# A decoder layer on eight cores: two modulation vectors computed by TensorE straight from the weight chunks

## The chip, the cores and the metric

The kernel runs on the eight cores of one Trainium2 chip. Each core has TensorE (PE, matrix products into PSUM), VectorE (DVE), ScalarE (ACT), GpSimd (POOL), SyncE (SP, here only the issuer of transfers) and its share of DMA engines. Two cores share one batch element: each computes half of its rows, the blocks of 128 dealt out in turn, and no core waits for another. The metric is the time on the device of the slowest core, in microseconds.

## The reference

One layer, with x of (4, 8192, 1024), a condition c of (4, 1024) and single-precision inputs:

```python
c_act = silu(c)
mod = c_act @ w_ada + b_ada                       # (B, 6D)
sh1, sc1, g1, sh2, sc2, g2 = split(mod, 6)
h = x * (1 + sc1) + sh1
q, k, v, z = split(h @ w_in, ...)                 # 512, 512, 512, 1024 columns
a = rms_norm(differential causal attention(q, k, v))
g_out = spatial gating of gelu(z) in chunks of 128 rows
x = layer_norm(ALPHA * x + (1 + g1) * (concat(a, g_out) @ w_out))
h = x * (1 + sc2) + sh2
x = layer_norm(ALPHA * x + (1 + g2) * ((silu(h @ w_gate) * (h @ w_up)) @ w_down))
```

What matters here is the second line: for each core's batch element it is a row of 1024 times a 1024x6144 matrix. Its first two parts, sh1 and sc1, are needed before the first row of x can be projected.

## The kernel before

`work_order()` writes one list of steps by hand, `ORDER`, and every engine's program walks it and does its own share of each step; semaphores tie them. The list begins with the modulation parts 0 and 1 (`mod_steps(0)`, `mod_steps(1)`), then the projections of the first two slots of 512 own and 512 partner rows (`first_slots()`), then attention with the other projections and modulation parts 2 to 5 woven in, then the output projection and the feed-forward stage, slot by slot.

The w_ada matrix lies in memory as 48 chunks of 128x1024 f32 (512 KB), eight for a part; chunk `kc` of a part holds the rows that belong to column `kc` of the condition's tile `cact` (128x8, after SiLU). The first 16 chunks use eight buffers, `wide[0..7]`: four in the big tile R (`wch`), two are the later PT tiles, two the later QT tiles. In the rows of the trace they are read as R, PT and QT.

One part goes like this. Step `mc` (eight times): DVE multiplies the chunk, 128x1024, by the condition's value of each partition and adds it to `acc` (lines 1044 and 1047). Step `mb`: DVE adds the bias to row 0 of `acc` (L1054). For parts 0 and 1 step `mt` follows: TensorE sums `acc` over its partitions into a column form with eight matmuls, a 128x128 block of `acc` as the stationary operand and a column of ones as the moving one (L842), and DVE adds 0 or 1 and puts the 128x8 result into `cols` (L1065). Parts 2 to 5 end in step `mf` instead, which gives a row on all partitions (L834, L1060).

Then DVE modulates the first tile of x, eight pieces of 128x512 (step `x`, L1098, bf16 into `hT`), and TensorE projects it: keys (`k`, L851), values (`v`, L858), queries (`q`, L865), and the gating's inputs (`zv` L872, `zu` L879). Their weights come as ten f32 loads of 1 MB (`wi_load`, L597) into two buffers, and ScalarE casts each to bf16 (L940).

SP issues the transfers in the order of the list, so a load stands behind every load before it: chunks 0 to 7, the two biases (L631), chunks 8 to 15, each when DVE has used the chunk that lay in its buffer (L587, through `mod_used`), then w_in 0 and 1 and the first x tile (L592), then x pieces of the second tile, each when the piece in its buffer is modulated (`x_mod`), then w_in 2 and 3, and so on.

Of the kernel before, what the change touches and what calls it, by code (L numbers as in the profile page):

```python
# [7 lines left out]
F32 = mybir.dt.float32  # L8
BF16 = mybir.dt.bfloat16
AF = mybir.ActivationFunctionType  # L10
ALU = mybir.AluOpType
# [32 lines left out]
def after(eng, sem, count):  # L44

    if count > 0:
        eng.wait_ge(sem, count)
# [48 lines left out]
def mod_steps(i):  # L96
    return ([("mc", i, kc) for kc in range(8)] + [("mb", i)]
            + ([("mf", i, 0), ("mf", i, 1)] if PARTS[i] >= 2 else [("mt", i)]))
# [287 lines left out]
def build_nc():  # L386
# [6 lines left out]
    w_ada = din("w_ada", [48 * 128, D])  # L393
    b_ada = din("b_ada", [1, 6 * D])
    w_in = din("w_in", [10 * 128, 2048])
    lam4 = din("lam4", [4, 64])
# [34 lines left out]
    with ExitStack() as st:  # L431
# [13 lines left out]
        subg = T("subg", [128, 128], F32)  # L445
        cols = T("cols", [128, 2, 8], F32)
        pbias = T("pbias_t", [128, 8], F32)
        small = T("small", [128, 64], F32)
# [68 lines left out]
            sem("ld_" + s) for s in ("ccol", "pbias", "lam", "subg", "sg", "wsp")]  # L517
        ws_masked = sem("ws_masked")
        all_rdy = sem("all_rdy")
        lam_sum, lam_exp, lam_rdy, silu_c = sem("lam_sum"), sem("lam_exp"), sem("lam_rdy"), sem("silu_c")  # L520
# [59 lines left out]
        def sp_program(e):  # L580
# [3 lines left out]
            def chunk_load(q):  # L584
                b, _, old = chunk_buf(q)
                after(e, mod_used, old + 1)
                e.dma_start(out=wide[b], in_=w_ada[q * 128:(q + 1) * 128, :]).then_inc(wch_ld[b], 16)  # L587
# [40 lines left out]
            for q in range(8):  # L628
                chunk_load(q)
            for i in range(2):  # L630
                e.dma_start(out=brow[i][0:1, :], in_=b_ada[0:1, PARTS[i] * 1024:PARTS[i] * 1024 + 1024]).then_inc(brow_ld[i], 16)  # L631
            n_mst = 0
# [3 lines left out]
            for step in ORDER:  # L636
                kind = step[0]
                if kind == "mc":
# [11 lines left out]
                    if step[2] == 0 and i > 1:  # L650
                        e.wait_ge(mod_acc, i - 1)
                        e.dma_start(out=brow[i % 2][0:1, :], in_=b_ada[0:1, PARTS[i] * 1024:PARTS[i] * 1024 + 1024]).then_inc(brow_ld[i % 2], 16)
# [53 lines left out]
                elif kind == "rows":  # L706
                    e.wait_ge(mod_acc, 6)
                    e.dma_start(out=g1, in_=bcast(ln1_g)).then_inc(rows_ld, 16)
# [45 lines left out]
        def pe_program(e):  # L754
# [31 lines left out]
            def values(n):  # L786
# [16 lines left out]
                ins.then_inc(pv_done, 1)  # L803

            n_a, n_d = 0, 0
            for step in ORDER:
                kind = step[0]
                key, begins, ends = group_key(step)
                if key is not None:
                    bk = ps[BANK[key]]  # L810
                    if begins:
                        bank_free(e, key)
# [18 lines left out]
                if kind == "mf":  # L831
                    i, half = step[1], step[2]
                    e.wait_ge(mod_acc, i + 1)
                    ins = e.matmul(out=bk, lhsT=ones_t[:, :], rhs=acc[:, half * 512:(half + 1) * 512], start=True, stop=True)  # L834
# [4 lines left out]
                elif kind == "mt":  # L839
                    e.wait_ge(mod_acc, step[1] + 1)  # L840
                    for kc in range(8):
                        ins = e.matmul(out=bk[:, kc:kc + 1], lhsT=acc[:, kc * 128:(kc + 1) * 128], rhs=ones_t[:, 0:1],  # L842
                                       start=(kc == 0), stop=True, skip_group_check=True)
                elif kind == "k":
# [181 lines left out]
        def dve_program(e):  # L1026
# [6 lines left out]
            for step in ORDER:  # L1033
                kind = step[0]
                key, begins, ends = group_key(step)
                if kind == "mc":
                    i, kc = step[1:]
# [3 lines left out]
                    if kc == 0:  # L1041
                        if i > 0:
                            group_done(e, ("mf", i - 1, 1) if PARTS[i - 1] >= 2 else ("mt", i - 1))
                        e.tensor_scalar(out=acc, in0=wide[b], scalar1=cact[:, 0:1], scalar2=None, op0=ALU.mult).then_inc(mod_used, 1)
                    else:
                        e.wait_ge(mod_used, n_used)
                        e.scalar_tensor_tensor(out=acc, in0=wide[b], scalar=cact[:, kc:kc + 1], in1=acc,  # L1047
                                               op0=ALU.mult, op1=ALU.add).then_inc(mod_used, 1)
                    n_used += 1
                elif kind == "mb":  # L1050
                    i = step[1]
                    e.wait_ge(brow_ld[i % 2], 16 * (i // 2 + 1))
                    e.wait_ge(mod_used, n_used)
# [8 lines left out]
                elif kind == "mt":  # L1062
                    i = step[1]
                    group_done(e, key)
                    e.tensor_scalar(out=cols[:, PARTS[i], :], in0=ps[BANK[key]][:, 0:8], scalar1=float(PARTS[i]),  # L1065
                                    scalar2=None, op0=ALU.add).then_inc(fev_d, 1)
                elif kind == "lam":
# [319 lines left out]
def make_in_maps(inp):  # L1387
# [3 lines left out]
    shared = {  # L1391
        "w_ada": chunks_of(sq("w_ada")), "b_ada": sq("b_ada").reshape(1, -1), "w_in": halves_of(tiles_of(sq("w_in"), 512)),
        "lam4": np.ascontiguousarray(np.stack([sq("lambda_q1"), sq("lambda_k1"), sq("lambda_q2"), sq("lambda_k2")], 0)),
# [37 lines left out]
```

## Time and profile before

| | us |
|---|---|
| median of three runs | 2532.87 |
| lowest, highest | 2527.84, 2536.95 |
| the profiled execution, slowest core's time | 2527.66 |
| its span, core 5, from the first to the last instruction | 2526.1 |
| TensorE busy in the span | 2340.2 (93%) |
| VectorE busy in the span | 1354.1 (54%) |

The profile is of one execution. Its span is that of core 5, the slowest; times in the rows below are microseconds from the start of that core's span, durations likewise unless marked ns. A busy share over the whole span is a mean over stages with different limits; the stage that the change touches is the first 45 us.

### The profile page before, as it was taken

How to read it: one execution, taken by the hardware profiler on the slowest of the kernel's cores; microseconds unless marked ns; L12 is line 12 of the kernel's file. 1: busy time of each engine (PE TensorE's matmuls, PEld its weight loads, DVE VectorE, ACT ScalarE, POOL GpSimd, SP SyncE). 2: the span in 40 equal slices, each digit the busy share in tenths (PEclk: the TensorE clock that was granted, in tenths of full speed). 3: DMA queues.
4: the chain of work that ended last, by engine and by line, in shares of the span. 5: the costliest groups of instructions: out<-in, count | busy, mean ns of one | idle time of the engine just before them, and what ended most of it. 6: DMA issues, size and time to landing. Idle time of an engine off the chain costs nothing.

```text
span 2526.1 us, 55420 instructions; the slowest of 8 cores (2494.6 to 2526.1 us)
## 1 busy us (share of the span) xinstructions
PE 2340.2 (93%) x20024; PEld 1305.1 (52%) x20024; DVE 1354.1 (54%) x2639; ACT 1264.5 (50%) x1417; POOL 448.4 (18%) x379
## 2 busy tenths in 40 slices
PE   3678899799998699999999999999999999999897
PEld 2234455455554455555555555555555555555343
DVE  5276785655656534654555464445536444453765
ACT  1224456455565465456556655555655565455010
POOL 0031231321422111013002101200210130013040
PEclk9889999999999899999999999999999999999999
DMA  9856999979737845565565656566564756446452
GB/s 284 260 154 144 211 217 226 220 180 223 197 100 234 193 153 166 166 186 182 190 183 172 232 163 185 185 199 179 164 227 155 197 168 215 153 164 192 155 183 95
DMA packets 228305, 470.85 MB, mean 186 GB/s; under 512 B 82886, under 2 KB 100038, under 8 KB 208332
## 3 DMA queue, kind: packets, MB, share of 16 engines
q1 hardware_dynamic: 144524, 287.31, 37.3%
q10 hardware_dynamic: 73728, 135.30, 18.7%
q0 software_dynamic: 9792, 44.70, 8.4%
q8 instruction: 171, 2.80, 0.5%
q14 instruction: 90, 0.74, 0.1%
HBM read 428.05 MB, written 65.54 MB: 195 GB/s over the span
## 4 chain that ended last, share of the span: by engine, by line
PE 75%; DVE 11%; DMA 7%; issue 4%; ACT 2%; SPq 1%; DVEq 0%; ACTq 0%; POOL 0%; POOLq 0%
PE pst L912 24%; PE pst L799 18%; PE pst L923 10%; PE pst L780 10%; PE pst L901 3%; PE pst L851 2%; PE pst L879 2%; DMA R<-w_in 2%; DMA R<-xT 2%; DMA R<-w_ada 2%; PE pst L865 1%; PE pst L858 1%; PE pst L872 1%; DVE R L1047 1%; PE pst L771 1%
## 5 line engine op out<-in xcount | busy, mean ns | idle before, releaser
L969 ACT ACTIVATE PT<-pst 128x1024 bf16<-128x1024 f32 x1088 | 1053.6, 1022 | 706.8 <-PE pst L780 705.7
L912 PE MATMUL pst<-S,R 128*128 128x512 bf16 x2816 | 650.4, 379 | 16.4 <-DMA S<-R 12.4
L799 PE MATMUL pst<-Vr,PT 128*128 128x129 bf16 x8448 | 582.8, 222 | 42.2 <-DVE Ocp L1155 37.3
L799 PEld LDWEIGHTS pst<-Vr,PT 128*128 128x128 bf16 x8448 | 488.5, 98 | 159.1 <-issue 158.9
L912 PEld LDWEIGHTS pst<-S,R 128*128 128x128 bf16 x2816 | 265.2, 98 | 292.0 <-issue 20.3
L780 PE MATMUL pst<-QT,Kr 64*128 64x256 bf16 x4352 | 337.6, 273 | 8.9 <-ACT PT L969 7.9
L923 PE MATMUL pst<-R 128*128 128x512 bf16 x1408 | 322.1, 379 | 5.5 <-DMA R<-wd_b 3.4
L1240 DVE SCALAR_TENSOR_TENSOR R<-R,pst 128x512 f32<-128x512 f32 x176 | 120.8, 686 | 321.8 <-ACT R L1023 321.2
L780 PEld LDWEIGHTS pst<-QT,Kr 64*128 64x128 bf16 x4352 | 167.9, 94 | 232.2 <-issue 211.6
L1023 ACT ACTIVATE R<-pst 128x512 f32<-128x512 f32 x176 | 105.1, 597 | 267.3 <-PE pst L912 261.3
L1248 DVE SCALAR_TENSOR_TENSOR R<-R,pst 128x512 bf16<-128x512 f32 x176 | 120.9, 687 | 195.7 <-PE pst L912 194.7
L1328 POOL TENSOR_TENSOR small<-small 128x2 f32<-128x2 f32 x64 | 50.8, 793 | 978.4 <-DVE small L1175 978.2
L923 PEld LDWEIGHTS pst<-R 128*128 128x128 bf16 x1408 | 133.0, 98 | 147.9 <-issue 7.4
L1334 POOL TENSOR_TENSOR lnt<-lnt,small 128x1 f32<-128x1 f32 x64 | 64.3, 1005 | 679.0 <-DVE lnt L1209 679.0
L1254 DVE TENSOR_TENSOR R<-pst,Grow 128x512 f32<-128x512 f32 x64 | 44.2, 691 | 196.6 <-PE pst L923 196.1
L851 PE MATMUL pst<-R 128*128 128x512 bf16 x512 | 127.9, 392 | 11.4 <-DVE R L1098 10.0
L858 PE MATMUL pst<-R 128*128 128x512 bf16 x512 | 124.6, 388 | 8.9 <-DVE R L1113 6.2
L901 PE MATMUL pst<-R 128*128 128x512 bf16 x512 | 119.8, 381 | 7.8 <-DVE R L1142 5.5
L1105 DVE CAST R<-pst 128x512 bf16<-128x512 f32 x36 | 24.8, 690 | 111.1 <-PE pst L851 111.1
L851 PEld LDWEIGHTS pst<-R 128*128 128x128 bf16 x512 | 48.6, 99 | 68.4 <-issue 25.9
L1354 POOL TENSOR_TENSOR R<-R 128x1024 f32<-128x1024 f32 x32 | 80.2, 2505 | 4.6
L858 PEld LDWEIGHTS pst<-R 128*128 128x128 bf16 x512 | 48.6, 100 | 61.1 <-issue 17.2
(114 smaller groups left out, 1915.3 us busy)
## 6 DMA issues: line engine op xcount, KB each, us to landing
Vr<-Vs ACTq DMA_DIRECT2D x256, 260.0 KB, 5.0
Kr<-KTs ACTq DMA_DIRECT2D x256, 256.0 KB, 4.6
R<-wg_b SPq DMA_DIRECT2D x40, 1024.0 KB, 6.4
R<-wu_b SPq DMA_DIRECT2D x40, 1024.0 KB, 7.3
R<-xT SPq DMA_DIRECT2D x128, 256.0 KB, 15.0
R<-wd_b SPq DMA_DIRECT2D x32, 1024.0 KB, 6.8
R<-w_ada SPq DMA_DIRECT2D x40, 512.0 KB, 14.3
R<-wo_b SPq DMA_DIRECT2D x16, 1024.0 KB, 7.1
```

Of the source, the lines that this page charges most:

```text
L780: ins = e.matmul(out=ps[2 * (g % 2) + m][:, t * 256:t * 256 + 256], lhsT=Kr[r][64 * m:64 * m + 64, kt * 128:kt * 128 + 128], rhs=QT[j % 2] ...
L799: ins = e.matmul(out=Oacc(m, tb), lhsT=PT[n % 2][:, pair, m, t, tb * 128:(tb + 1) * 128], rhs=Vr[r][:, (starts[pair] + t) % 8, 0:129], sta ...
L851: ins = e.matmul(out=bk, lhsT=W[1][:, kc, h * 128:(h + 1) * 128], rhs=hT[t][:, kc, :], start=(kc == 0), stop=(kc == 7))
L858: ins = e.matmul(out=bk, lhsT=hT[t][:, kc, tb * 128:(tb + 1) * 128], rhs=W[2][:, kc, :], start=(kc == 0), stop=(kc == 7))
L901: ins = e.matmul(out=bk, lhsT=mixT[:, c, tb * 128:(tb + 1) * 128], rhs=tile_of("wo", j, dh)[:, c, :], start=(c == 0), stop=(c == 7))
L912: ins = e.matmul(out=bk, lhsT=tile_of(wk, j, fg)[:, kc, fl * 128:(fl + 1) * 128], rhs=hT2[:, kc, :], start=(kc == 0), stop=(kc == 7))
L923: ins = e.matmul(out=bk, lhsT=actT[:, fc, tb * 128:(tb + 1) * 128], rhs=tile_of("wd", j, dh, part)[:, kk, :], start=(fc == 0), stop=(fc == ...
L969: e.activation(out=dst, in_=src, func=AF.Exp, scale=0.125).then_inc(p_rdy, 1)
L1023: e.activation(out=th[fc % 2], in_=ps[BANK[key]], func=AF.Tanh, scale=0.5).then_inc(th_rdy, 1)
L1240: e.scalar_tensor_tensor(out=gs[fc % 2], in0=th[fc % 2], scalar=1.0, in1=ps[BANK[key]], op0=ALU.add, op1=ALU.mult).then_inc(fev_d, 1)
L1248: e.scalar_tensor_tensor(out=actT[:, fc, :], in0=gs[fc % 2], scalar=0.5, in1=ps[BANK[key]], op0=ALU.mult, op1=ALU.mult).then_inc(fev_d, 1)
L1354: e.tensor_tensor(out=buf, in0=buf, in1=L1B, op=ALU.add).then_inc(xp_rdy, 1)
```

## The change

Parts 0 and 1 of the modulation no longer go through DVE. For each chunk TensorE runs eight matmuls: the stationary operand is a 128x128 f32 block of the chunk, as it was loaded, and the moving operand is one column of `cact`. The products of the eight chunks add up in one PSUM bank, in columns 0 to 7, so the result of a part stands there in column form. DVE then adds 0 or 1 and the bias, which is loaded once in column form (`b_col`, 128x16), in one operation. Buffers are given free by TensorE (`mod_pe`, or the finished group for the last chunk of a part). Parts 2 to 5 are computed as before, with their counts of `mod_used` and `mod_acc` moved by two parts.

```diff
 def mod_steps(i):
-    return ([("mc", i, kc) for kc in range(8)] + [("mb", i)]
+    return ([("mc", i, kc) for kc in range(8)] + ([("mb", i)] if i > 1 else [])
             + ([("mf", i, 0), ("mf", i, 1)] if PARTS[i] >= 2 else [("mt", i)]))
...
             def chunk_load(q):
                 b, _, old = chunk_buf(q)
-                after(e, mod_used, old + 1)
+                if old >= 16:
+                    e.wait_ge(mod_used, old - 15)
+                elif old >= 0 and old % 8 == 7:
+                    group_done(e, ("mt", old // 8))
+                elif old >= 0:
+                    e.wait_ge(mod_pe, 7 * (old // 8) + old % 8 + 1)
...
-            for i in range(2):
-                e.dma_start(out=brow[i][0:1, :], in_=b_ada[0:1, PARTS[i] * 1024:PARTS[i] * 1024 + 1024]).then_inc(brow_ld[i], 16)
+            e.dma_start(out=bcol[:, :], in_=b_col).then_inc(ld_bcol, 16)
...
+            def mod_chunk(i, kc):
+                b, turn, _ = chunk_buf(8 * i + kc)
+                e.wait_ge(wch_ld[b], 16 * turn)
+                for n in range(8):
+                    ins = e.matmul(out=ps[BANK[("mt", i)]][:, n:n + 1], lhsT=wide[b][:, n * 128:(n + 1) * 128], rhs=cact[:, kc:kc + 1],
+                                   start=(kc == 0 and n == 0), stop=(kc == 7), skip_group_check=True)
+                return ins
+
+            e.wait_ge(silu_c, 1)
             n_a, n_d = 0, 0
             for step in ORDER:
                 kind = step[0]
                 key, begins, ends = group_key(step)
+                if kind == "mc" and step[1] < 2 and step[2] < 7:
+                    mod_chunk(step[1], step[2]).then_inc(mod_pe, 1)
...
                 elif kind == "mt":
-                    e.wait_ge(mod_acc, step[1] + 1)
-                    for kc in range(8):
-                        ins = e.matmul(out=bk[:, kc:kc + 1], lhsT=acc[:, kc * 128:(kc + 1) * 128], rhs=ones_t[:, 0:1],
-                                       start=(kc == 0), stop=True, skip_group_check=True)
+                    ins = mod_chunk(step[1], 7)
...
-                if kind == "mc":
+                if kind == "mc" and step[1] > 1:
...
-                    e.tensor_scalar(out=cols[:, PARTS[i], :], in0=ps[BANK[key]][:, 0:8], scalar1=float(PARTS[i]),
-                                    scalar2=None, op0=ALU.add).then_inc(fev_d, 1)
+                    e.wait_ge(ld_bcol, 16)
+                    e.scalar_tensor_tensor(out=cols[:, i, :], in0=ps[BANK[key]][:, 0:8], scalar=float(i), in1=bcol[:, 8 * i:8 * i + 8],
+                                           op0=ALU.add, op1=ALU.add).then_inc(fev_d, 1)
```

TensorE's row at the start of the program, before: two groups with ones, then the key projection.

```order
L842 MATMUL pst<-ones_t,R 128x1 [waits mod_acc]
L842 MATMUL pst<-ones_t,R 128x1 x7
L842 MATMUL pst<-ones_t,R 128x1 [waits mod_acc]
L842 MATMUL pst<-ones_t,R 128x1 x7
L851 MATMUL pst<-R 128x512 [waits wi_rdy,x_mod]
```

The same place after the change (`small` is the tile that holds `cact`; the first chunks of part 0 are shown, and the other twelve follow in the same form).

```order
L816 MATMUL pst<-small,R 128x1 [waits silu_c,wch_ld0]
L816 MATMUL pst<-small,R 128x1 x7
L816 MATMUL pst<-small,R 128x1 [waits wch_ld1]
L816 MATMUL pst<-small,R 128x1 x7
L816 MATMUL pst<-small,R 128x1 [waits wch_ld2]
L816 MATMUL pst<-small,R 128x1 x7
L816 MATMUL pst<-small,R 128x1 [waits wch_ld3]
L816 MATMUL pst<-small,R 128x1 x7
```

The 16 matmuls ahead of the key projection have become 128, and each chunk's first waits for the chunk's load instead of for DVE.

SP's row at the same place, before: the second eight chunks and what stands behind them.

```order
L587 DMA R<-w_ada 128x1024 [waits mod_used] x4
L587 DMA PT<-w_ada 128x1024 [waits mod_used] x2
L587 DMA QT<-w_ada 128x1024 [waits mod_used] x2
L597 DMA R<-w_in 128x2048 x2
L592 DMA R<-xT 128x512 x8
```

And after.

```order
L595 DMA R<-w_ada 128x1024 [waits mod_pe] x4
L595 DMA PT<-w_ada 128x1024 [waits mod_pe] x2
L595 DMA QT<-w_ada 128x1024 [waits mod_pe]
L595 DMA QT<-w_ada 128x1024 [waits f_mm]
L605 DMA R<-w_in 128x2048 x2
L600 DMA R<-xT 128x512 x8
```

The order is kept; the loads wait for TensorE in place of DVE, the last of them for the finished part 0, and w_in and x stand behind it.

## Rows read from the trace of the kernel before

**Rows 1.** The page: its head, busy time by engine, the ending chain by engine.

```profile
span 2526.1 us, 55420 instructions; the slowest of 8 cores (2494.6 to 2526.1 us)
PE 2340.2 (93%) x20024; PEld 1305.1 (52%) x20024; DVE 1354.1 (54%) x2639; ACT 1264.5 (50%) x1417; POOL 448.4 (18%) x379
...
PE 75%; DVE 11%; DMA 7%; issue 4%; ACT 2%; SPq 1%; DVEq 0%; ACTq 0%; POOL 0%; POOLq 0%
```

**Rows 2.** Stretches, core 5: length, busy by engine, clock, DMA share, GB/s.

```profile
20.00:40.00 20.00, 4.75 (x22) 4.72 (x23) 13.50 (x12) 3.33 (x2) 0.00 (x0) 1.00 0.98 324
...
7.00:41.00 34.00, 5.75 (x27) 5.72 (x27) 22.07 (x19) 3.82 (x2) 0.00 (x0) 1.00 0.98 318
...
43.50:44.50 1.00, 1.00 (x3) 0.27 (x3) 1.00 (x3) 0.00 (x0) 0.00 (x0) 1.00 0.46 121
```

**Rows 3.** Instructions in time, core 5: start, us, what, idle before and releaser.

```profile
7.75 0.75 DVE L1044 TENSOR_SCALAR R<-R,small 128x1024 f32<-128x1024 f32 x1 [5.09 <-DMA R<-w_ada]
9.06 1.28 DVE L1047 SCALAR_TENSOR_TENSOR R<-R,small 128x1024 f32<-128x1024 f32 x1 [0.56 <-DMA R<-w_ada]
...
21.27 1.21 DVE L1054 TENSOR_TENSOR R<-R 1x1024 f32<-1x1024 f32 x1
...
22.63 3.54 PE L842 MATMUL pst<-ones_t,R 128*128 128x1 f32 x16 [22.63 <-DVE R L1054]
...
37.43 1.21 DVE L1054 TENSOR_TENSOR R<-R 1x1024 f32<-1x1024 f32 x1
...
38.79 3.55 PE L842 MATMUL pst<-ones_t,R 128*128 128x1 f32 x16 [12.62 <-DVE R L1054]
...
42.45 0.17 DVE L1065 TENSOR_SCALAR cols<-pst 128x8 f32<-128x8 f32 x1 [3.80 <-PE pst L842]
42.79 3.74 DVE L1098 TENSOR_SCALAR R<-R,cols 128x512 bf16<-128x512 f32 x8 [0.18 <-DVE cols L1065]
...
43.48 11.02 PE L851 MATMUL pst<-R 128*128 128x512 bf16 x38 [1.14 <-DVE R L1098]
```

**Rows 4.** Line 842, core 5: count, duration in ns (min/median/max), first and last start.

```profile
L842 PEld LDWEIGHTS pst<-ones_t,R x32: 286/333/338, 22.6 to 41.9; 128*128 128x128 f32 x32
L842 PE MATMUL pst<-ones_t,R x32: 342/352/353, 22.6 to 42.0; 128*128 128x1 f32 x32
```

**Rows 5.** SP's issues and ScalarE's casts in time; time to landing of w_ada.

```profile
21.62 1.01 SPq L597 DMA_DIRECT2D R<-w_in  x2
...
47.14 1.32 SPq L597 DMA_DIRECT2D R<-w_in  x2
...
35.97 1.91 ACT L940 ACTIVATE R<-R 128x2048 bf16<-128x2048 f32 x1 [30.86 <-DMA R<-w_in]
38.58 1.91 ACT L940 ACTIVATE R<-R 128x2048 bf16<-128x2048 f32 x1 [0.70 <-DMA R<-w_in]
...
R<-w_ada SPq DMA_DIRECT2D x40, 512.0 KB, 14.3
```

**Rows 6.** Waits in the first 145 us, core 5: total us, times, longest.

```profile
PE pst L872 <- ACT R L1002: 9.8, 1, 9.8
...
PE pst L879 <- ACT R L940: 6.3, 1, 6.3
...
PE pst L858 <- ACT R L940: 2.8, 1, 2.8
```

**Rows 7.** TensorE's pace: stretches, weight loads in time (core 5), line 842 (core 0).

```profile
46.50:47.50 1.00, 1.00 (x4) 1.00 0.92 277
...
66.00:67.00 1.00, 1.00 (x4) 0.50 1.01 219
...
47.91 0.15 PEld L851 LDWEIGHTS pst<-R 128*128 128x128 bf16 x1 [0.28 <-issue]
48.34 0.76 PEld L851 LDWEIGHTS pst<-R 128*128 128x128 bf16 x4 [0.28 <-issue]
...
L842 PE MATMUL pst<-ones_t,R x16: 344/352/353, 38.6 to 41.8; 128*128 128x1 f32 x16
```

More of the change, by code:

```diff
@@ L394, in build_nc @@
     b_ada = din("b_ada", [1, 6 * D])
+    b_col = din("b_col", [128, 16])
     w_in = din("w_in", [10 * 128, 2048])
@@ L446, in build_nc @@
         cols = T("cols", [128, 2, 8], F32)
+        bcol = T("bcol", [128, 16], F32)
         pbias = T("pbias_t", [128, 8], F32)
@@ L518, in build_nc @@
         ws_masked = sem("ws_masked")
+        mod_pe, ld_bcol = sem("mod_pe"), sem("ld_bcol")
         all_rdy = sem("all_rdy")
@@ L650, in sp_program @@
                     if step[2] == 0 and i > 1:
-                        e.wait_ge(mod_acc, i - 1)
+                        after(e, mod_acc, i - 3)
                         e.dma_start(out=brow[i % 2][0:1, :], in_=b_ada[0:1, PARTS[i] * 1024:PARTS[i] * 1024 + 1024]).then_inc(brow_ld[i % 2], 16)
@@ L706, in sp_program @@
                 elif kind == "rows":
-                    e.wait_ge(mod_acc, 6)
+                    e.wait_ge(mod_acc, 4)
                     e.dma_start(out=g1, in_=bcast(ln1_g)).then_inc(rows_ld, 16)
@@ L832, in pe_program @@
                     i, half = step[1], step[2]
-                    e.wait_ge(mod_acc, i + 1)
+                    e.wait_ge(mod_acc, i - 1)
                     ins = e.matmul(out=bk, lhsT=ones_t[:, :], rhs=acc[:, half * 512:(half + 1) * 512], start=True, stop=True)
@@ L1041, in dve_program @@
                     if kc == 0:
-                        if i > 0:
-                            group_done(e, ("mf", i - 1, 1) if PARTS[i - 1] >= 2 else ("mt", i - 1))
+                        if i > 2:
+                            group_done(e, ("mf", i - 1, 1))
                         e.tensor_scalar(out=acc, in0=wide[b], scalar1=cact[:, 0:1], scalar2=None, op0=ALU.mult).then_inc(mod_used, 1)
@@ L1051, in dve_program @@
                     i = step[1]
-                    e.wait_ge(brow_ld[i % 2], 16 * (i // 2 + 1))
+                    e.wait_ge(brow_ld[i % 2], 16 * (i // 2))
                     e.wait_ge(mod_used, n_used)
@@ L1391, in make_in_maps @@
     shared = {
-        "w_ada": chunks_of(sq("w_ada")), "b_ada": sq("b_ada").reshape(1, -1), "w_in": halves_of(tiles_of(sq("w_in"), 512)),
+        "w_ada": chunks_of(sq("w_ada")), "b_ada": sq("b_ada").reshape(1, -1),
+        "b_col": np.ascontiguousarray(sq("b_ada").reshape(-1)[0:2 * D].reshape(16, 128).T), "w_in": halves_of(tiles_of(sq("w_in"), 512)),
         "lam4": np.ascontiguousarray(np.stack([sq("lambda_q1"), sq("lambda_k1"), sq("lambda_q2"), sq("lambda_k2")], 0)),
```

## The prediction, made before the changed kernel was run

> **What bounds the kernel now.** I read the views in this order: the page's busy shares, then stretches of the start, then the start in order of time, then what TensorE waited for there. Over the span TensorE (PE) is busy 93%, VectorE (DVE) 54%, and TensorE has three quarters of the chain that ended last [rows 1]. So the kernel as a whole is bound by TensorE, and its share says nothing of the start: in the stretch from 20 to 40 us TensorE works 4.75 us and DVE 13.50, with the DMA engines at 0.98 of their share [rows 2], and TensorE has done nothing before 22.63 [rows 3]. Who sets the end of that stretch is read in order of time [rows 3]. Chunk 0 of w_ada is there at 7.75; DVE's eight operations and the bias follow at the pace of the chunks and end at 22.48; TensorE turns the sum into a column until 26.17; DVE then does part 1 and ends it at 38.64; TensorE again until 42.34; the eight modulations of x start at 42.79, and the first projection at 43.48. Nothing of the rest can begin before 42.79, so the start is a chain w_ada, DVE, TensorE, DVE, and whatever moves 42.79 moves everything behind it. From 43.48 on, TensorE is the engine that counts, apart from waits for w_in up to 121 us.
>
> **What the change removes.** Sixteen sums of 128x1024 on DVE (0.75 us for the first of a part, 1.28 us for each of the other seven, 9.7 us a part), two bias additions of 1.21 us, and two groups of eight matmuls with ones (3.54 and 3.55 us) [rows 3]. The two 4 KB bias loads become one small load; SP issues it in the same place and it lands in the shadow of the chunks. ScalarE and GpSimd keep their rows. DVE's new operation on the column has the same 128x8 shape as the old one, 0.17 us [rows 3]; I cost the added bias operand at nothing. All of DVE's sums lay on the chain, except where they waited for chunks.
>
> **What it adds.** For each of 16 chunks TensorE runs eight matmuls of one column, each with a 128x128 f32 block of the chunk as its stationary operand: 128 matmuls. The trace has this very shape. The old group with ones is eight such matmuls, and the trace shows them as 16 weight loads and 16 matmuls, all of 128x128 f32 and 128x1 [rows 3, 4]: two of each per instruction of the program. The 16 passes take 3.54 us from the start of the first to the end of the last, and the last alone 0.35 us, so a pass starts every (3.54 - 0.35) / 15 = 0.213 us. Eight instructions cost 16 x 0.213 = 3.40 us in a running stream, and 16 chunks 256 x 0.213 = 54.5 us. That is more than the 19.4 us of DVE's sums and 7.1 us of column groups which it replaces, even with the DMA waits between them.
>
> The chunks come fast enough. DVE found the first two at 7.75 and 9.06 and was through with eight by 21.27 [rows 3], 1.7 us a chunk; TensorE would want one every 3.4 us: 7.8, 11.2, 14.6, 18.0. A buffer is free when TensorE is through with it, so chunk 8 is asked for at 11.2 and wanted at 35. The tightest is chunk 15, asked for when part 0 is done, at 7.8 + 27.2 = 35, and wanted at 7.8 + 15 x 3.4 = 58.8: 24 us of cover, against a median of 14.3 us to landing [rows 5].
>
> So TensorE is done at 7.8 + 54.5 + 0.35 = 62.7, and the step from its end to the first modulation, 42.79 - 42.34 = 0.45 us [rows 3], is kept: modulations start at 63.1 in place of 42.79, **20.3 us later**. The upper bound: if each chunk's wait breaks the stream, a chunk costs the isolated group, 3.54 us, plus some 0.1 us, the gap seen from TensorE's end to the next engine's start (42.34 to 42.45). 16 x 3.64 = 58.2 us, hence 24 us later. The waits are for semaphores already raised, so the value lies near the lower end; I take 21.
>
> **What is moved behind it.** SP issues in one row: the loads of w_in 0 and 1 and of the first x tile stand behind the load of chunk 15, so they go out at 35 instead of 21.62 [rows 5]. There are 4 MB of them behind a half-MB chunk. At the 318 GB/s of the loaded stretch [rows 2] that is 15 us, with two casts of 1.91 us: ready by about 54, nine us before they are wanted. If TensorE's stream took half as long that cover would be gone, and w_in would be the bound (the first rival). DVE has nothing to do in its new idle time: its next instruction is the column's. TensorE's row has the projections behind the stream, and nothing else that could fill it.
>
> **Is the 21 us got back later?** After the start TensorE waits for casts of w_in, 2.8 + 6.3 us, and 9.8 us for ScalarE's copies, which stand behind a cast [rows 6]. Loads that came early during the longer start could shorten these. But w_in 2 was issued at 47.14 and its buffer had been free since 37.88 (cast of w_in 0, 35.97 + 1.91): what held it was its place in SP's row, behind x loads that wait for modulations [rows 5]. It stays tied to them and moves with them. Nor was the DMA behind at that point: 0.46 busy in the us after 43.5 [rows 2]. The state of queues and buffers at the first modulation is thus the same before and after, and I expect a plain shift.
>
> **The clock.** The price rests on TensorE's clock. In the clock column the start reads 1.00, but the pace says otherwise: four 512-column matmuls fall into the us from 46.5, and the same count into the one from 66 with a granted clock of 0.50; the weight loads at 47.91 and 48.34 are 0.43 us apart, and the four from 48.34 on take 0.76 us together [rows 7]. So the first stage runs at the 1.2 GHz level though the column shows no record of it, and a pass of 0.213 us is at that level too. It stayed there through both groups with ones, 3.5 us each of unbroken passes, and through the first matmuls behind them; it rose near 48.4, after almost 5 us of 512-column matmuls. Core 0's second group tells the same, 0.352 us a matmul to its last [rows 7]. A stream of one-column passes, as the trace shows it, has not raised the clock; but none in the trace lasts 55 us.
>
> The Trainium skill, page "TensorE: Matmul & The Clock Gate", Part 1, The HAM clock gate, says that sustained activity of the engine releases it to full rate. By that rule the long stream would run mostly at 2.4 GHz; it is the first rival. The same page's section on LDWEIGHTS prices a load by its columns at the lower clock rate, 107 ns for 128; with one load per instruction the whole stream would be an estimated 13.7 us and the chunks' arrival would bound the start, but here the rows show two loads per instruction and 213 ns each, and the measurement decides.
>
> **Rivals.**
> 1. *The clock rises in the stream (no slower).* A pass of 0.107 us makes a chunk 1.7 us, about the pace at which chunks land: half a MB at 318 GB/s is 1.6 us. Sixteen chunks are then through at about 34 us, and the bound is w_in 1, landed at 38.58 and cast by 40.49 [rows 5], and the x tile behind it. That starts the projections up to 3 us earlier than 43.48, and at the higher clock from the first matmul on, which saves at most 2 more. The time is 2528 to 2533, within 0.3%. It decides from a rise in the first 10 us or so; a later rise lands between. For: no stream so long in the trace. Against: two groups of 3.5 us each without a rise, which came only at 48.4 [rows 4, 7]. I give 9%, later rises included.
> 2. *The loads run ahead and the waits for w_in shrink.* At most 2.8 + 6.3 + 9.8 = 18.9 us come back: 2554 - 19 = 2535. Against it stand SP's row and the free buffer. 4%.
> 3. *Each chunk costs more than the isolated group*, by a gap of over 0.1 us per chunk, or the shifted loads meet the chip's other traffic worse: 2558 and up. 5%.
> 4. *A real gain* of over 0.3% would need the start to end before 35 us, when w_in and x are not yet in; 2%.
>
> **How the numbers follow.** The profiled execution took 2527.66 us for a span of 2526.1, at the low end of the three runs (2527.84 to 2536.95, median 2532.87). With 21 us the profiled execution would be 2549, and the median 2532.87 + 21 = **2554 us**. The forecast case holds 80%: 2528 + 20 = 2548 at the low end, 2537 + 24 = 2561 at the high one. The cores' own spans differ by 31 us (2494.6 to 2526.1) [rows 1], so which is slowest can change, a few us either way: 2543 to 2562 as the range, with rivals 1, 2 and most of 4 left out below. A difference over 0.3% (7.6 us), about what a measurement of this kernel can tell from no change: faster 2%, within that 9%, slower 89%.
>
> **What would show it.** Right: 256 matmul records of 128x1 f32 at the new line between about 7.8 and 63, 0.213 us apart; DVE idle there; first modulation at 63 to 67; w_in 0 cast near 48; then every stage 20 to 24 us later, the waits for w_in unchanged. Wrong: passes of 0.11 us from some point on (rival 1), w_in waits shrunk by more than 5 us (rival 2), or gaps between chunks over 0.2 us (rival 3).

## The result and the profile after

The changed kernel took 2552.5 us (median of five), the kernel before 2532.9: a ratio of 1.0081, 95% interval 1.0058 to 1.0104, some 20 us slower. Some executions of a program on all eight cores are disturbed and longer; the ratios here leave them out (one of the changed kernel's five), and where most of a run's executions are of that kind only the ratio or a single execution is given.

The page of the changed kernel, its slowest core 1: head, busy time by engine, and TensorE's and DVE's busy tenths in 40 slices of some 64 us.

```profile
span 2547.6 us, 55828 instructions; the slowest of 8 cores (2532.9 to 2547.6 us)
PE 2392.6 (94%) x20248; PEld 1354.1 (53%) x20248; DVE 1333.3 (52%) x2621; ACT 1264.1 (50%) x1417; POOL 448.3 (18%) x379
...
PE   8878899798999699999999999999999999999897
...
DVE  0455875654756633654545365444535544444765
```

The same two lines of the page before:

```profile
PE   3678899799998699999999999999999999999897
...
DVE  5276785655656534654555464445536444453765
```

Against [rows 1], TensorE is busy 52.4 us longer and has 224 matmuls more (256 one-column passes in, 32 out), DVE is busy 20.8 us less. Of the 52.4 us, 54.75 - 7.1 = 47.7 are the new passes less the old groups with ones; the two profiles are of different cores, and no run explains the rest. TensorE's share rose and the kernel got slower: the new work is real time on TensorE, in the first slice, where TensorE went from 3 to 8 tenths and DVE from 5 to 0.

The start in order of time, core 1 (start, us, what, idle before it and who ended that):

```profile
8.24 13.78 PE L816 MATMUL pst<-small,R 128*128 128x1 f32 x64 [8.24 <-DMA R<-w_ada]
...
35.53 13.79 PE L816 MATMUL pst<-small,R 128*128 128x1 f32 x64
35.86 0.17 DVE L1081 SCALAR_TENSOR_TENSOR cols<-pst,bcol 128x8 f32<-128x8 f32 x1 [33.21 <-PE pst L816]
36.13 0.90 SPq L605 DMA_DIRECT2D R<-w_in  x2
37.06 30.80 SPq L600 DMA_DIRECT2D R<-xT  x16
44.98 1.91 ACT L955 ACTIVATE R<-R 128x2048 bf16<-128x2048 f32 x1 [39.22 <-DMA R<-w_in]
48.89 1.91 ACT L955 ACTIVATE R<-R 128x2048 bf16<-128x2048 f32 x1 [2.00 <-DMA R<-w_in]
...
56.02 6.97 PE L816 MATMUL pst<-small,QT 128*128 128x1 f32 x32
63.16 0.17 DVE L1081 SCALAR_TENSOR_TENSOR cols<-pst,bcol 128x8 f32<-128x8 f32 x1 [27.13 <-PE pst L816]
63.50 3.74 DVE L1114 TENSOR_SCALAR R<-R,cols 128x512 bf16<-128x512 f32 x8 [0.18 <-DVE cols L1081]
...
64.19 10.97 PE L866 MATMUL pst<-R 128*128 128x512 bf16 x36 [1.21 <-DVE R L1114]
```

These rows answer to [rows 3]. TensorE waits once, for chunk 0, and then streams for 62.99 - 8.24 = 54.75 us without a gap: 256 passes of 0.213 us and the last one's end. The group of 64 passes takes (13.78 - 0.35) / 63 = 0.213 us each. The first modulation is at 63.50 instead of 42.79, 20.7 us later, and the key projection at 64.19 instead of 43.48, 20.7 us later. ScalarE's two rows show the cover that was predicted: w_in 0 and 1 are cast by 50.8, nearly 13 us before the first modulation.

TensorE's waits in the first 165 us, core 5 of the changed kernel, which answer to [rows 6] (in us, times, longest), and one stretch of core 1 as the key projection begins:

```profile
PE pst L887 <- ACT R L1017: 8.8, 1, 8.8
...
PE pst L894 <- ACT R L955: 4.3, 1, 4.3
PE pst L880 <- ACT R L955: 3.7, 1, 3.7
PE pst L873 <- ACT R L955: 2.6, 1, 2.6
```

```profile
64.19:65.19 1.00, 1.00 (x3) 0.29 (x3) 1.00 (x3) 0.00 (x0) 0.00 (x0) 1.00 0.07 14
```

In sum 19.4 us, against 20.3 before on the same core (the three of [rows 6] and 1.4 for the queries). The cores scatter by more than that: these waits sum to 13.5 to 22.8 us on the eight cores before (mean 18.9) and to 13.8 to 22.3 after (mean 19.7). The DMA engines stood nearly idle (0.07 of their share) when the key projection began, where they had 0.46 in [rows 2]; these waits show no gain from that head start. The delay was not given back.

### The profile page after: what moved, and what is told of

It reads as the page before. It is cut to its first block, busy times and chain, and to the rows that moved or that the text cites. A ratio compares the mean times of both kernels' runs of the same rounds, so it can differ in the third digit from the quotient of the medians.

```text
span 2547.6 us, 55828 instructions; the slowest of 8 cores (2532.9 to 2547.6 us)
## 1 busy us (share of the span) xinstructions
PE 2392.6 (94%) x20248; PEld 1354.1 (53%) x20248; DVE 1333.3 (52%) x2621; ACT 1264.1 (50%) x1417; POOL 448.3 (18%) x379
## 3 DMA queue, kind: packets, MB, share of 16 engines
q10 hardware_dynamic: 73728, 135.30, 18.5%
## 4 chain that ended last, share of the span: by engine, by line
PE 79%; DVE 9%; DMA 6%; issue 3%; ACT 2%; SPq 0%; DVEq 0%; ACTq 0%; POOL 0%; POOLq 0%
PE pst L927 24%; PE pst L806 19%; PE pst L938 11%; PE pst L787 10%; PE pst L916 4%; DMA R<-w_in 2%; PE pst L894 2%; PE pst L816 2%; PE pst L866 2%; DMA R<-w_ada 2%; PE pst L887 2%; PE pst L873 1%; PE pst L880 1%; DMA Vr<-Vs 1%; DVE Ocp L1171 1%
## 5 line engine op out<-in xcount | busy, mean ns | idle before, releaser
L938 PE MATMUL pst<-R 128*128 128x512 bf16 x1408 | 326.5, 383 | 5.6 <-DMA R<-wd_b 3.6
L1344 POOL TENSOR_TENSOR small<-small 128x2 f32<-128x2 f32 x64 | 50.8, 793 | 976.7 <-DVE small L1191 976.5
L938 PEld LDWEIGHTS pst<-R 128*128 128x128 bf16 x1408 | 134.3, 99 | 151.0 <-issue 13.0
L866 PE MATMUL pst<-R 128*128 128x512 bf16 x512 | 128.3, 393 | 9.4 <-DVE R L1114 9.2
L873 PE MATMUL pst<-R 128*128 128x512 bf16 x512 | 124.2, 387 | 8.0 <-DVE R L1129 5.5
L916 PE MATMUL pst<-R 128*128 128x512 bf16 x512 | 122.0, 385 | 7.7 <-DVE R L1158 5.2
L866 PEld LDWEIGHTS pst<-R 128*128 128x128 bf16 x512 | 48.9, 100 | 66.4 <-issue 23.9
L880 PE MATMUL pst<-R 128*128 128x512 bf16 x256 | 68.1, 402 | 12.8 <-ACT R L955 4.9
```

Of the source, the lines that this page charges most:

```text
L866: ins = e.matmul(out=bk, lhsT=W[1][:, kc, h * 128:(h + 1) * 128], rhs=hT[t][:, kc, :], start=(kc == 0), stop=(kc == 7))
L873: ins = e.matmul(out=bk, lhsT=hT[t][:, kc, tb * 128:(tb + 1) * 128], rhs=W[2][:, kc, :], start=(kc == 0), stop=(kc == 7))
L880: ins = e.matmul(out=bk, lhsT=W[0][:, kc, h * 128:(h + 1) * 128], rhs=hT[0][:, kc, :], start=(kc == 0), stop=(kc == 7))
L916: ins = e.matmul(out=bk, lhsT=mixT[:, c, tb * 128:(tb + 1) * 128], rhs=tile_of("wo", j, dh)[:, c, :], start=(c == 0), stop=(c == 7))
L938: ins = e.matmul(out=bk, lhsT=actT[:, fc, tb * 128:(tb + 1) * 128], rhs=tile_of("wd", j, dh, part)[:, kk, :], start=(fc == 0), stop=(fc == ...
```

## The experiments

One theory (A) says that the loss is a delay at the start, priced by TensorE's passes at the 1.2 GHz level, and passed on whole. Against it stand: later waits give part of it back (B), the clock rises in a longer or wider stream (C, F), the long stream harms later stages (D), the pass is bound by something else than the clock (E), or the hand-over itself costs (in the second experiment). Each run's "before" is the kernel before on the same chip. The first four ran on one chip, the next three on a second, the last two on a third; the level of before differed (2529, 2521 and 2526 us), so only ratios are compared.

### Twice the passes

```diff
-                for n in range(8):
+                for n in range(16):
-                    ... lhsT=wide[b][:, n * 128:(n + 1) * 128] ...
+                    ... lhsT=wide[b][:, n % 8 * 128:(n % 8 + 1) * 128] ...
```

> The changed kernel with every one-column matmul of the two parts issued twice, the second time into columns 8 to 15 of the same bank, which nobody reads; the output is unchanged. Theory A (the loss is a delay at the start, priced by TensorE's passes of 0.213 us at the lower clock, and passed on whole): 256 more passes, 54.6 us more; first modulation at 63.5 + 54.6 = 118 us; about 2552 + 55 = 2607 us, 75 us over before. Theory B (the loads run ahead during a long start and later waits for w_in shrink): up to 10 to 20 us of it come back, 2587 to 2597. Theory C (the clock rises once a stream of this kind is long enough): passes of 0.107 us from some point past 63 us on, 2555 to 2590.

Measured: ratio 1.0296 (1.0266 to 1.0326), 75 us over before. In order of time, core 1:

```profile
8.13 27.44 PE L816 MATMUL pst<-small,R 128*128 128x1 f32 x128 [8.13 <-DMA R<-w_ada]
...
118.02 3.74 DVE L1114 TENSOR_SCALAR R<-R,cols 128x512 bf16<-128x512 f32 x8 [0.18 <-DVE cols L1081]
...
118.71 9.40 PE L866 MATMUL pst<-R 128*128 128x512 bf16 x35 [1.22 <-DVE R L1114]
```

512 passes take 109.4 us, 0.213 each to the end of the stream. The key projection starts 75.2 us later than before, and the kernel is 75 us slower. Nothing came back, and the waits for ScalarE are as long as before (19.3 us in the mean of the cores, against 18.9), which ends B. And a stream of 109 us never reached the higher clock, which ends C for this kind of stream.

### Half the passes

```diff
-                for n in range(8):
+                for n in range(8 if kc == 0 else 4):
```

> The changed kernel with eight matmuls only for the first chunk of a part and four for each of the other seven (columns 4 to 7 of the result leave out seven of eight products, so the output is another). 144 passes, 30.7 us of TensorE. Theory A: TensorE would be through at 7.8 + 31 = 39; then the loads of w_in and x bound the start, first projection between 41 and 44 us, time within 3 us of before, 2530 to 2536. If the price were not the passes' (a fixed cost of handing the parts to TensorE), the time stays above 2542.

Measured: ratio 0.9991 (0.9973 to 1.0009), no difference from before. DVE's rows, core 7:

```profile
38.12 0.17 DVE L1081 SCALAR_TENSOR_TENSOR cols<-pst,bcol 128x8 f32<-128x8 f32 x1 [15.19 <-PE pst L816]
43.37 5.18 DVE L1114 TENSOR_SCALAR R<-R,cols 128x512 bf16<-128x512 f32 x8 [5.08 <-DMA R<-xT]
```

Handing the parts to TensorE costs nothing that shows. The columns are ready at 38.3, and then DVE waits 5.08 us for x: the start has a second bound, the transfers. On this core the first modulation starts at 43.4, on the eight cores at 41.0 to 43.6, where it started at 42.6 to 43.7 before. And the eight modulations of the tile now take 5.18 us, 0.65 us each, where they took 3.74 [rows 3]. So the change could have gained next to nothing even with half the passes; the bf16 run below shows the same with nearly no work on TensorE.

### The same delay made by DVE

```diff
                     e.wait_ge(wch_ld[b], 16 * turn)
+                    if i < 2:
+                        seq.settle(e)
+                        seq.link(e.scalar_tensor_tensor(out=Grow[0][:, :], in0=wide[b], scalar=cact[:, kc:kc + 1], in1=wide[b],
+                                                        op0=ALU.mult, op1=ALU.add))
```

> The kernel before, with DVE making each of the 16 chunk sums of parts 0 and 1 a second time into a tile that is overwritten later; output unchanged, TensorE as before. It delays the start on DVE by about 16 x 1.35 = 21 us less the time it waited for chunks, some 18 us. Theory A (only the delay counts, whichever engine makes it): the time rises by as much as the first modulation moves, within 3 us: 2548 to 2554. Theory D (the loss comes of the long stream on TensorE, through clock or power in the stages behind it): less than half of that, under 2542.

Measured: ratio 1.0056 (1.0033 to 1.0079), 14 us. In order of time, core 2, the slowest:

```profile
56.14 2.37 DVE L1102 TENSOR_SCALAR R<-R,cols 128x512 bf16<-128x512 f32 x5 [0.18 <-DVE cols L1069]
...
56.80 0.10 PEld L851 LDWEIGHTS pst<-R 128*128 128x128 bf16 x1 [1.20 <-issue]
```

The first modulation is 13.35 us later than before. The size of the delay was overrated, 18 for 13.4: the sums of this run start 1.20 us apart, so sixteen more are 19.1 us and not 21, and some 6 us of them, not 3, fell into time in which DVE had waited. But the time followed the delay: 14 us for 13.4, with TensorE as before. D is not needed; whichever engine makes the start longer, the kernel gets longer by about as much.

### A moving operand of 64 columns

```diff
-                    ... out=ps[...][:, n:n + 1], ..., rhs=cact[:, kc:kc + 1],
+                    ... out=ps[...][:, n * 64:n * 64 + 64], ..., rhs=cw[:, kc, :],
...
```

> The changed kernel with a moving operand of 64 columns in place of one (the condition's column and 63 of zeros, results 64 columns apart in the bank); output unchanged, number of passes unchanged. Theory A: a pass is as long as its weight load, 128 columns twice at 1.2 GHz, so 64 moving columns hide behind it: 0.213 us a pass and 2552 us, as long as the clock stays. If the clock rises with more columns moved, passes of 0.107 us, the start is bound by loads, first projection at 41 to 44 us, 2528 to 2536. If columns add to the pass, over 0.26 us a pass and over 2563 us.

Measured: ratio 1.0093 (1.0064 to 1.0122). The line of the stream, core 3: duration in ns, first and last start.

```profile
L817 PEld LDWEIGHTS pst<-cw,R x128: 287/333/333, 8.2 to 48.9; 128*128 128x128 f32 x128
L817 PE MATMUL pst<-cw,R x128: 421/421/445, 8.2 to 49.0; 128*128 128x64 f32 x128
```

A matmul is recorded 69 ns longer (421 for 352), yet the starts are where they were (last of this group at 49.0 both times) and the weight loads are as long: 64 columns hide behind a weight load of 0.213 us. So the price is the load of the f32 stationary operand, and the one column that moves adds nothing to it. The clock stayed.

### Operands exchanged

```diff
-                for n in range(8):
-                    ... lhsT=wide[b][:, n * 128:(n + 1) * 128], rhs=cact[:, kc:kc + 1],
+                for n in range(2):
+                    ... out=ps[2 + 2 * i + n][0:1, :], lhsT=cact[:, kc:kc + 1], rhs=wide[b][:, n * 512:(n + 1) * 512],
...
```

> The changed kernel with the operands exchanged: the condition's column is the stationary operand, the chunk's two halves of 512 columns are the moving one, the part is a row in PSUM, which DVE copies to SBUF and TensorE turns into a column with eight matmuls of one partition; output unchanged. Four records a chunk. At 1.2 GHz each would take 0.85 us, 3.4 us a chunk, so as long as the changed kernel plus some 10 us for row and column: first projection at 73 us, 2560 us. If the clock rises under 512-column matmuls, as it did in the key projection at 48 us, a chunk costs 1.7 us, the pace at which chunks land: first projection at 43 to 50 us, 2530 to 2541. I expect the second.

Measured: ratio 1.0005 (0.9983 to 1.0027). In order of time, core 4, and two stretches of TensorE's (length, busy, matmuls, clock, DMA share, GB/s):

```profile
7.94 8.79 PE L814 MATMUL pst<-R,small 128*1 128x512 f32 x16 [7.94 <-DMA R<-w_ada]
...
26.90 7.03 PE L814 MATMUL pst<-R,small 128*1 128x512 f32 x16
...
42.26 1.91 PE L858 MATMUL pst<-ones_t,Grow 1*128 1x1 f32 x16 [1.47 <-DVE Grow L1081]
...
45.36 0.10 PEld L867 LDWEIGHTS pst<-R 128*128 128x128 bf16 x1 [1.27 <-issue]
...
45.85 9.16 PE L867 MATMUL pst<-R 128*128 128x512 bf16 x34 [1.68 <-DVE R L1117]
```

```profile
8.00:10.00 2.00, 2.00 (x3) 1.00 0.98 289
...
12.00:14.00 2.00, 2.00 (x7) 1.00 0.93 293
```

The same sums by the same engine, with the chunk moving: the stretch of two us from 8 holds three matmuls, that from 12 seven, those cut by its edges included. The first 16 took 8.79 us and a later 16 7.03. The clock rose to the 2.4 GHz level after 3.6 us of 512-column matmuls on this core (2.9 to 5.8 on the eight), and from then on a chunk costs four records of 0.43 us, 1.7 us, the pace at which chunks land. Before the rise they are 0.85 us apart, 3.4 us a chunk, as long as in the changed kernel. So the exchange does not make a chunk cheaper at the same clock; it gains because the clock rises.

The small groups that follow (16 passes with a 128-column f32 weight load, 1.91 us, the last alone 0.24) run at (1.91 - 0.24) / 15 = 0.11 us a pass. That is about the price which the first rival put on a pass at the higher level.

The kernel is as fast as before, not faster: the row must still be copied by DVE and turned into a column. The first weight load of the key projection is at 45.36, and its first matmul has no record. On three other cores (1, 6 and 7) the clock fell again at 25.5 to 27.2, after TensorE had waited 1.5 us for DVE's copy of part 0 and had gone on with the small group; their key projection started at 49.2 to 50.4. The other five waited as long and kept the clock until 45.1 to 45.7; no run here settles why these three lost it.

### A part by both engines

```diff
+BY_PE = (0, 3, 7)
+BY_DVE = (1, 2, 4, 5, 6)
...
-                    ins = mod_chunk(step[1], 7)
+                    e.wait_ge(mod_used, 5 * step[1] + 5)
+                    for n in range(8):
+                        ins = e.matmul(out=bk[:, n:n + 1], lhsT=accs[step[1]][:, n * 128:(n + 1) * 128], rhs=ones_t[:, 0:1],
+                                       start=False, stop=False, skip_group_check=True)
+                    ins = mod_chunk(step[1], 7)
...
```

> Per part, TensorE takes chunks 0, 3 and 7 straight and DVE the other five, into an accumulator of its own for each part; TensorE adds DVE's sum into the same bank ahead of chunk 7, and the bias comes as a column; output unchanged. TensorE: 8 x 16 passes a part over both kinds = 64 passes, 13.6 us a part, 27 us in all, beside the chunks' arrival of 13 us a part. TensorE through at 35 to 37 us, earlier than before (42.3). Theory A: the bound is then w_in 1, cast at about 40.5, and the x tile, so the first projection starts at 40 to 42.5 us, 1 to 3 us before the kernel before's 43.5; time 2529 to 2533, not to be told from before. If instead loads have slack that the profile does not show, first projection at 37 and 2526.

Measured: ratio 1.0015 (0.9996 to 1.0034). In order of time, core 7:

```profile
27.13 0.95 SPq L610 DMA_DIRECT2D R<-w_in  x2
...
19.71 3.55 PE L865 MATMUL pst<-ones_t,R 128*128 128x1 f32 x16 [3.03 <-DVE R L1069]
...
36.84 3.55 PE L821 MATMUL pst<-small,QT 128*128 128x1 f32 x16
...
43.26 3.84 DVE L1135 TENSOR_SCALAR R<-R,cols 128x512 bf16<-128x512 f32 x6 [2.52 <-DMA R<-xT]
```

One stretch of DVE's (length, busy, clock, DMA share, GB/s), core 5 of the kernel before and core 7 of this run:

```profile
3.00:43.00 40.00, 22.45 (x21) 1.00 0.98 310
...
3.00:43.00 40.00, 12.05 (x12) 1.00 0.97 300
```

TensorE was through at 40.4, not at 35 to 37: its chunks 0 and 3 were done early, then it waited for DVE's sum until 19.7, and from there six groups of 16 passes ran without a gap. The expected 1 to 3 us at the key projection did not come on this core, the slowest, where it started at 43.95. On the other seven it came: their first weight loads are at 40.8 to 42.4. But the pieces of x then follow 0.65 us apart where they followed 0.46 before, and the eighth weight load is at 47.1 in the mean of the eight cores, against 46.8 before.

Chunk 15's load waits for the finished part 0, and w_in and x stand behind it in SP's row: they went out at 27.13 instead of 21.62 [rows 5]. That cost little. w_in 1 was cast by 41.05 instead of 40.49, and the DMA engines were as busy from 3 to 43 us (0.97 of their share) as before (0.98). In the run with half the passes w_in went out earlier, at 23.04 on its core 7, and x came no earlier: the first modulation, which waited for x, was at 42.4 in the mean of the cores there and at 41.3 here. This speaks for the number of bytes ahead of x, more than the moment of the issue, as what sets its arrival; no run separates the two. The expectation had the start about right and missed that the pieces of x follow too slowly to keep the gain.

### bf16 operands

```diff
-                    ... lhsT=wide[b][:, n * 128:(n + 1) * 128], rhs=cact[:, kc:kc + 1],
+                    ... lhsT=wide[b].bitcast(BF16).rearrange("p (n two) -> p n two", two=2)[:, n * 128:(n + 1) * 128, 1], rhs=cb[:, kc:kc + 1],
...
```

> The changed kernel with bf16 operands: the stationary one reads only the upper 16 bits of each f32 weight (every other bf16 element of the chunk, so weights are cut, not rounded), the condition's column is cast. One load and one matmul per instruction instead of two. Theory A (a pass is 128 columns loaded twice for f32, 0.213 us): a pass of 0.107 us at 1.2 GHz and 128 passes, 0.85 us a chunk, under the chunks' arrival, so TensorE is through at about 35 us and the loads of w_in and x bound the start: first projection at 40 to 43 us, 2529 to 2534. If the price were per instruction, not per load, 0.43 us each, the time stays at 2552.

Measured: ratio 1.0015 (0.9976 to 1.0053). In order of time, core 2:

```profile
33.28 0.35 PE L817 MATMUL pst<-cb,QT 128*128 128x1 bf16 x8 [1.55 <-DMA QT<-w_ada]
...
40.28 0.55 DVE L1116 TENSOR_SCALAR R<-R,cols 128x512 bf16<-128x512 f32 x1 [6.30 <-DMA R<-xT]
...
41.06 0.10 PEld L867 LDWEIGHTS pst<-R 128*128 128x128 bf16 x1 [7.51 <-issue]
...
42.27 2.61 PE L867 MATMUL pst<-R 128*128 128x512 bf16 x4 [8.63 <-DVE R L1116]
```

A chunk's eight matmuls take 0.35 us, where f32 takes 3.4 and where I had expected 0.85: (0.35 - 0.165) / 7 = 0.026 us a matmul, with 0.165 us for the last alone, one sixteenth of the f32 instruction's two passes. The columns are ready some 29 us earlier than in the changed kernel, and x is still not there: DVE waits for it until 40.28. The first weight load of the key projection is at 41.06, 2.4 us before the kernel before (43.45); its first matmul has no record, and the row at 42.27 begins with the second. In the mean of the eight cores it is 2.0 us earlier. By the eighth weight load 0.3 us are left of that (46.6 against 46.8), because the pieces of x follow 0.65 us apart. The time cannot be told from before. The Trainium skill, page "TensorE: Matmul & The Clock Gate", section "Weight-path perf modes", says that a load of 128 weights is read 32 bits at a time if the type is not f32, two bf16 elements at once. The row agrees in direction; why the factor is 16 and not less, no run here settles.

### A burst of wide matmuls ahead of the stream

```diff
+            def busy(n):
+                for _ in range(n):
+                    e.matmul(out=ps[5][:, :], lhsT=identb[:, :], rhs=S[:, 0:256].bitcast(BF16), start=True, stop=True)
+
...
+            busy(12)
...
```

> The changed kernel with 12 bf16 matmuls of 512 columns (zeros, into a bank that nobody reads) on TensorE ahead of the first chunk, from about 3 us on, so some 5 us of them at 1.2 GHz; output unchanged. It separates two readings of the stream's pace. Theory A (the one-column stream neither raises nor holds the clock; a pass is 0.107 us at 2.4 GHz and 0.213 at 1.2 GHz): the stream starts at the higher clock, passes 0.107 to 0.11 us apart for some us, then 0.213 again; first modulation 1 to 4 us earlier than in the changed kernel less what the burst delays, 60 to 64 us; 2547 to 2553. Theory E (the pass is bound by something other than the clock): 0.213 from the first. Theory F (the stream holds a clock once raised): 0.107 throughout, first modulation near 41 us, 2530.

Measured: ratio 1.0090 (1.0065 to 1.0114). TensorE's stretches, core 6 (length, busy, matmuls, granted clock, DMA share, GB/s):

```profile
8.00:10.00 2.00, 1.70 (x16) 1.00 0.85 250
10.00:12.00 2.00, 2.00 (x13) 0.63 1.02 350
12.00:14.00 2.00, 2.00 (x11) 0.50 0.97 303
...
58.00:60.00 2.00, 2.00 (x11) 0.50 0.00 0
```

And its first weight load of the key projection:

```profile
62.21 0.10 PEld L873 LDWEIGHTS pst<-R 128*128 128x128 bf16 x1 [1.27 <-issue]
```

The burst raised the clock, and the stream began at 0.11 us a pass: 16 in 1.70 us. TensorE stood idle for 0.5 us between the burst and the stream. By about 10.5 the clock had fallen to 0.50 (9.4 to 12.0 on the eight cores), and now that there is a record of it the column shows 0.50 all through the stream, at nine to ten passes in two us (the count of 11 takes in those cut by the edges). Three things follow: the stream runs at 1.2 GHz in the changed kernel too, where the column shows 1.00; a pass costs half at the higher level (against E); and a stream of one-column matmuls does not keep a clock that it was given (against F). The key projection starts at 62.2, 2.0 us earlier than in the changed kernel.

### The burst, and a wide matmul ahead of every second instruction

> As the run before, and with four more such 512-column matmuls in every chunk, one ahead of each second one-column matmul. If the clock stays raised: a chunk costs 16 x 0.107 + 4 x 0.216 = 2.6 us, 41 us in all, first modulation at 49 to 52 us, about 8 us over before, 2539 to 2543, faster than the changed kernel in spite of 64 matmuls more. If it falls back all the same: 3.4 + 4 x 0.43 = 5.1 us a chunk, first modulation near 91 us, 2580. I expect the first with 2 to 1.

Its edit is the last one's `busy(12)` and one `busy(1)` ahead of every second of a chunk's eight matmuls. Measured: 2557.5 us in the execution profiled, against a median of 2526.0 before; one execution gives no ratio. In order of time, core 3:

```profile
12.68 0.50 PE L818 MATMUL pst<-small,R 128*128 128x1 f32 x4
13.04 0.41 PE L824 MATMUL pst<-S,identb 128*128 128x512 bf16 x1
13.26 0.84 PE L818 MATMUL pst<-small,R 128*128 128x1 f32 x4
...
74.76 3.74 DVE L1123 TENSOR_SCALAR R<-R,cols 128x512 bf16<-128x512 f32 x8 [0.18 <-DVE cols L1090]
```

On this core, the slowest, the clock held to 13.3, longer than without the wide matmuls (about 10.5), then fell, and four passes went from 0.50 to 0.84 us. On the other seven it fell between 14.1 and 26.1, and on none did it rise again before the key projection. So the wide matmuls hold the clock for longer, but not through the stream. My two to one for the held clock was wrong. The other branch was dearer than measured, too: first modulation at 74.8, not 91. A wide matmul with four passes takes 1.09 us at the lower level, 4.4 us a chunk and not 5.1; that part of the wide matmul's time hides behind a weight load is argued, not shown. The first modulation is 32.0 us later than before (42.79), and the one execution 31.5 us longer.

### The runs in one table

Start of the key projection, taken from its first weight load because some first matmuls have no record: on the profiled core (43.45 before), how much later that is, the same in the mean of the eight cores (43.55 before), and the time from the ratio (times 2532.85):

| | profiled core, us | later by | mean of eight cores later by | time over before (95% interval) |
|---|---|---|---|---|
| changed kernel | 64.16 | 20.7 | 20.5 | 20.5 (15 to 26) |
| twice the passes | 118.68 | 75.2 | 74.9 | 75 (67 to 83) |
| half the passes | 44.03 | 0.6 | -0.5 | -2 (-7 to 2) |
| delay by DVE | 56.80 | 13.4 | 13.3 | 14 (8 to 20) |
| 64 columns | 64.23 | 20.8 | 20.7 | 24 (16 to 31) |
| operands exchanged | 45.36 | 1.9 | 3.3 | 1 (-4 to 7) |
| both engines | 43.92 | 0.5 | -1.6 | 4 (-1 to 9) |
| bf16 | 41.06 | -2.4 | -2.0 | 4 (-6 to 13) |
| burst ahead | 62.21 | 18.8 | 18.5 | 23 (16 to 29) |

On the profiled core the shift lies within the interval of every time. The mean shift does too, except with both engines (-1.6, under -1), where the slow pieces of x take the early start back.

## Why the prediction held, and where it was off

**The price.** 54.5 us of passes and 0.35 for the last were predicted, 54.75 us measured. Taken from another line of the program, the price held because the instruction was the same in shape and type; the 64-column run showed why the moving operand did not matter. No gap at the chunks' waits was seen, so the value lay at the lower bound.

**The shift.** 20.3 us was the plain sum for the first modulation, and 20.7 measured; the slowest core's first chunk was there at 8.24 instead of 7.75, which is the difference to 0.1 us. The forecast of 21 us gave 2554 and 2552.5 was measured.

**The cover.** The load of w_in went out at 36.13 (35 predicted) and was cast by 50.8 (54 predicted). The prediction had put 4 MB ahead of the casts, of which 2 MB are the x tile that stands behind w_in.

**Nothing back.** The prediction said that queues and buffers would be in the same state at the first modulation as before. This was off: the DMA engines were emptier, 0.07 of their share for 0.46. It did not matter, since the waits for ScalarE stayed as long (18.9 us before, 19.7 after, 19.3 with twice the passes, in the mean of the cores). The conclusion stood, and the run with twice the passes made it firm.

**The clock.** That the stage runs at 1.2 GHz while the column reads 1.00 is borne out by the run with the burst, whose column shows 0.50 at the same pace. The first rival's price (0.107 us a pass) was nearly right, 0.11 measured, and its condition did not come about. The Trainium skill's rule on the clock gate (page "TensorE: Matmul & The Clock Gate", Part 1, The HAM clock gate), that sustained matmul activity releases the clock, holds in the run with exchanged operands, which rose after 2.9 to 5.8 us, and not for 54.75 us of gapless one-column matmuls.

**What the change could bring at best.** The prediction bounded a free TensorE at 3 to 5 us. The bf16 run, with 0.35 us of TensorE's time a chunk, measured 2.4 us at the first weight load of the key projection, 0.3 us at the eighth, and nothing that shows in the time. In the runs in which the columns are ready early (half the passes, both engines, bf16) the first piece of x is modulated at 39.7 to 43.6 and the others follow 0.65 us apart, with the DMA engines at 0.97 of their share from 3 to 43 us on the profiled cores. The prediction had seen x behind w_in as a bound of the start, and not that its pieces come too slowly to pass the gain on.

**Left open.** The slowest core's span grew by 21.5 us in the two profiled executions, but the mean of the eight spans by 28.6 (2510.9 to 2539.5). The first of these is one execution, and such means differ by 10 us between eight executions of the kernel before in the next session (2509.9 to 2519.7). Averaged over the executions that the ratios use, the mean span rose by 75.9 us with twice the passes, 14.4 with the delay by DVE, 24.5 with 64 columns and 21.1 with the burst, where the mean start of the key projection moved by 74.9, 13.3, 20.7 and 18.5. With both engines and with bf16 it rose by 5.8 and 3.8, though the key projection started earlier. So the shift explains nearly all of a long delay, and up to 7 us are left that no run here explains.

## What to carry to other kernels

A product with one column of f32 costs TensorE two full weight loads per 128x128 block (0.43 us at the 1.2 GHz level). Letting the big operand move cost as much per chunk at that level (3.4 us); it paid here because the clock rose under it, to 1.7 us. In bf16 a chunk took 0.35 us. Before taking work from an engine at the start of a kernel, look at what the start is bound by next; here x arrived at 40 to 43 us, where the engine that was relieved had let the first modulation start at 42.8. And an engine that is idle in a stage is cheap only as long as its new work is shorter than what it replaces on the chain.

## What the runs showed of the hardware that I had not expected

A bf16 weight load of 128 columns with a one-column matmul goes through in 0.026 us at the start of the program, against 0.426 us for the f32 instruction, although its operand was read with a stride of two elements. The clock column reads 1.00 until TensorE's first recorded change of clock, even when the pace is that of 1.2 GHz. A stream with TensorE busy in every row, one 512-column matmul to four one-column passes, still let the clock fall, at 13.3 to 26.1 us on the eight cores of the one execution profiled, after a burst that had ended by 8.4 us and a pause of at most 1 us.
